# Exponentials split around a silu, a projection block loaded one stage earlier, and gate and query work moved within a hybrid decoder block

**Profiler page.** One profiled execution on the slowest core, in us unless ns is written; L12 is line 12 of the kernel. 1 busy time (PEld: TensorE's weight loads), 2 busy tenths in 40 slices (PEclk: granted clock), 3 DMA queues, 4 the chain that ended last, 5 costly groups with the idle time before them and its releaser, 6 DMA issues. The chain is left out here.

```text
span 949.5 us, 13513 instructions; the slowest of 8 cores (941.9 to 949.5 us)
## 1 busy us (share of the span) xinstructions
PE 788.2 (83%) x5096; PEld 562.0 (59%) x5096; DVE 580.5 (61%) x1270; ACT 271.7 (29%) x568; POOL 316.0 (33%) x313
## 2 busy tenths in 40 slices
PE   5999999999959879999897988777676767668776
PEld 4889889999958668888743863332222222223222
DVE  6636676679855657777643567473737474743435
ACT  5544434322235742322210233021212121111112
POOL 6613233210000055877500234424232343333330
PEclk9999999999988979999999898878787888887879
DMA  8016233332386611111859699999999999999995
GB/s 244 31 31 118 55 59 75 53 75 89 47 263 238 232 55 36 42 38 38 295 167 342 233 329 342 331 343 327 346 334 338 332 335 338 337 336 331 339 330 213
DMA packets 64487, 200.20 MB, mean 211 GB/s; under 512 B 31223, under 2 KB 37895, under 8 KB 46120
## 3 DMA queue, kind: packets, MB, share of 16 engines
q0 software_dynamic: 18736, 134.23, 41.6%
q1 hardware_dynamic: 36856, 62.90, 22.3%
q10 hardware_dynamic: 8832, 2.23, 1.1%
HBM read 193.79 MB, written 5.55 MB: 210 GB/s over the span
## 5 line engine op out<-in xcount | busy, mean ns | idle before, releaser
L1793 PE MATMUL peer_acc<-peer_rows,peer_diag 128*128 128x512 f32 x176 | 93.8, 694 | 34.5 <-ACT peer_diag L1847 34.5
L1793 PE MATMUL peer_acc<-vT,peer_diag 128*128 128x512 f32 x168 | 93.4, 707 | 34.7 <-ACT peer_diag L1847 34.7
L1793 PE MATMUL peer_acc<-kT,peer_diag 128*128 128x512 f32 x168 | 94.2, 713 | 33.2 <-ACT peer_diag L1847 33.2
L1793 PEld LDWEIGHTS peer_acc<-peer_rows,peer_diag 128*128 128x128 f32 x176 | 38.4, 223 | 89.7 <-issue 47.5
L1793 PEld LDWEIGHTS peer_acc<-vT,peer_diag 128*128 128x128 f32 x168 | 37.5, 229 | 89.0 <-issue 46.1
L1793 PEld LDWEIGHTS peer_acc<-kT,peer_diag 128*128 128x128 f32 x168 | 37.7, 231 | 87.4 <-issue 45.2
L1842 ACT ACTIVATE peer_gelu<-peer_hid 128x4 f32<-128x4 f32 (+2 forms) x36 | 7.4, 205 | 277.8 <-DVE vT L1925 98.5
L1925 DVE SCALAR_TENSOR_TENSOR vT<-vT,h_own 128x1024 f32<-128x1024 f32 x42 | 51.1, 1225 | 53.0 <-DMA vT<-in_peer_uv,peer_idx 53.0
L1925 DVE SCALAR_TENSOR_TENSOR peer_rows<-peer_rows,h_own 128x1024 f32<-128x1024 f32 x44 | 53.1, 1224 | 48.5 <-DMA peer_rows<-in_peer_uv,peer_idx 48.4
L1925 DVE SCALAR_TENSOR_TENSOR kT<-kT,h_own 128x1024 f32<-128x1024 f32 x42 | 51.1, 1224 | 49.5 <-DMA kT<-in_peer_uv,peer_idx 49.5
L1748 POOL DMA_INDIRECT vT<-in_peer_uv,peer_idx x42 | 49.3, 1173 | 86.3 <-PE peer_acc L1793 78.6
(11 more groups left out here) (409 smaller groups left out, 1487.5 us busy)
## 6 DMA issues: line engine op xcount, KB each, us to landing
own_wg<-in_w_gates SPq DMA_DIRECT2D x12, 1024.0 KB, 6.4
w_kv<-in_w_kv SPq DMA_DIRECT2D x15, 512.0 KB, 5.0
kT<-in_x SPq DMA_DIRECT2D x8, 512.0 KB, 9.9
vT<-in_w_branches SPq DMA_DIRECT2D x1, 4096.0 KB, 21.8
w_query<-in_w_query SPq DMA_DIRECT2D x4, 1024.0 KB, 21.0
w_own<-in_w_own SPq DMA_DIRECT2D x6, 512.0 KB, 8.0
a_skewed<-room ACTq DMA_DIRECT2D x8, 272.0 KB, 4.1
an<-a_skewed SPq DMA_DIRECT2D x17, 128.0 KB
```

The lines of the kernel that those rows point to most:

```text
L1793: return nc.tensor.matmul(ACC[:, c, :], DIAG[s % DIAGS][:], ROWS[s % RING][:, D + c * 512:D + (c + 1) * 512], start=False, stop=s == SLOTS ...
```

**Timings so far.**

| what | value |
|---|---|
| median of three runs | 951.38 us |
| the profiled execution's own time | 951.17 us |
| its span on the slowest core | 949.5 us (cores 941.9 to 949.5) |
| keys' stage, 20 to 262 us | TensorE busy 232.65 of 242.00 us, granted clock 0.99, DMA share 0.32 |
| own stage, 262 to 300 us | TensorE busy 28.66 of 38.00 us, clock 0.87, DMA share 0.82, 270 GB/s |
| own stage, 300 to 318 us | TensorE busy 15.66 of 18.00 us, clock 0.91, DMA share 0.43 |
| own stage, 318 to 334 us | TensorE busy 15.26 of 16.00 us, clock 1.00, DMA share 0.84, 306 GB/s |
| delta stage, 345 to 450 us | TensorE busy 99.65 of 105.00 us, ScalarE 29.40 us, clock 0.95 |

**Task.**

```python
def _hybrid_mixer(h, w_in, pool_w, pool_scale, ...):
    proj = jnp.einsum('bld,dn->bln', h, w_in)
    xp, qkv, z, b_logit, a_logit, gate_pool, gate_delta = jnp.split(proj, cuts, axis=-1)
    y_pool = _causal_multiscale_pool(xp, pool_w) * pool_scale
    y_a = jnp.einsum('blc,cd->bld', y_pool, w_br_pool)
    qkv = jax.nn.silu(_causal_depthwise_conv(qkv, conv_w))
    q, k, v = jnp.split(qkv, 3, axis=-1)
    q = _l2norm(to_heads(q)) * (DN_HEAD_DIM ** -0.5)
    k = _l2norm(to_heads(k))
    ...
    o = _gated_delta_rule_chunked(padt(q), padt(k), padt(v), padt(beta), padt(g))[:, pad:]
    o = o * lax.rsqrt(jnp.mean(jnp.square(o), axis=-1, keepdims=True) + RMS_EPS) * onorm_g
    o = o * jax.nn.silu(to_heads(z))
    y_b = jnp.einsum('blc,cd->bld', o.reshape(bsz, length, DN_WIDTH), w_br_delta)
    merged = jax.nn.sigmoid(gate_pool) * y_a + jax.nn.sigmoid(gate_delta) * y_b
    return jnp.einsum('bld,de->ble', merged, w_out)

def _gated_delta_rule_chunked(q, k, v, beta, g):
    ...
    gcum = jnp.cumsum(gch, axis=-1)
    diff = gcum[..., :, None] - gcum[..., None, :]
    decay = jnp.where(causal, jnp.exp(jnp.where(causal, diff, 0.0)), 0.0)
    a_mat = jnp.where(strict, jnp.einsum('nbhid,nbhjd->nbhij', kb, kc) * decay, 0.0)
    ...
    q_dec = qc * jnp.exp(gcum)[..., None]
```

**Change tried.** Of the three exponentials of a pair, two now stand ahead of the silu of the block before, the third behind it. The fourth own block (n = 3) is loaded in the keys' stage into the first buffer, as soon as the first own block's products have ended; the later blocks' buffers follow a table. Gate z, its splits and its turn come one projection later, and the first gate pieces are issued behind later blocks. The logarithm, sum and exponentials of the queries' factors move from the own stage's end into the delta stage, at the loads of chunks 5, 7, 9 and 11. The diff, without the lines that only declare the semaphores and buffers:

```diff
@@ -61,6 +61,7 @@
 PARTS_16 = (range(0, 6), range(6, 12), range(12, N_CHUNKS))
 KV_BUFS = 1
 DECAY_RING = 3
+OWN_SLOT = (0, 1, 2, 0, 1, 3, 2, 0, 1, 3, 2, 0)
 OWN_AHEAD = 2
 NH = D // 512
 EDGE = 4
@@ -442,6 +443,17 @@
     sp.dma_start(k[name][u][:], io[name][n].rearrange("p (b c) -> p b c", c=P)).then_inc(k[f"{name}_in"][u], 16)
 
 
+def load_own(sp, k, io, n):
+
+    u = OWN_SLOT[n]
+    sp.dma_start(k["w_own"][u][:], io["w_own"][n].rearrange("p (b c) -> p b c", c=P)).then_inc(k["w_own_in"][u], 16)
+
+
+def own_landed(n):
+
+    return 16 * OWN_SLOT[:n + 1].count(OWN_SLOT[n])
+
+
 def keys_values_phase(nc, k, io):
 
 
@@ -475,7 +487,7 @@
         pieces_left = lambda n: {0: (2,), 1: (1, 2)}.get(n, range(PIECES))
         consts_in, w_in = ph.sem("consts_in"), k["w_kv_in"]
         sig = {n: ph.sem(n) for n in ("setup", "wh", "wl", "mm", "y", "c", "silu", "ba_mm", "ba_rows", "ba_t", "ba_read", "a_act", "a_dve",
-                                      "g", "g_half", "consts", "sums", "ends", "exp", "g_parts", "gd", "d_raw", "e", "em", "gram_raw", "bk", "a1", "a", "rows")}
+                                      "g", "g_half", "consts", "sums", "ends", "exp", "g_parts", "gd", "d_raw", "e", "em", "gram_raw", "bk", "a1", "a", "rows", "own_mm")}
         zeroed, a_stored, gathered = ph.sem("zeroed"), ph.sem("a_stored"), ph.sem("gathered")
         own = ph.sem("dve_own")
         block = ph.block()
...
@@ -522,6 +534,8 @@
             for s in range(SLOTS_16):
                 for m in range(PAIRS):
                     sp.dma_start(blocks_of(io["z_skewed"], s, m), lanes(BZ, s, m)).then_inc(k["z_stored"], 16)
+            sp.wait_ge(sig["own_mm"], 1)
+            load_own(sp, k, io, OWN_AHEAD + 1)
 
         @block.gpsimd
         def _(pool):
@@ -623,7 +637,8 @@
                     for i in range(OWN_AHEAD):
                         pe.wait_ge(k["w_own_in"][i], 16)
                         for b in range(DB):
-                            nc.tensor.matmul(X[i][:, 0:WIN], k["w_own"][i][:, b, :], k["hT_win"][:, b, :], start=b == 0, stop=b == DB - 1)
+                            last = nc.tensor.matmul(X[i][:, 0:WIN], k["w_own"][i][:, b, :], k["hT_win"][:, b, :], start=b == 0, stop=b == DB - 1)
+                        last.then_inc(sig["own_mm"], 1)
                     break
                 for b in range(DB):
                     if n == 1 and b == 0:
@@ -672,6 +687,11 @@
             act.wait_ge(sig["ba_mm"], 1)
             nc.scalar.copy(ba[:, PAD + BOUNDS[PIECES - 1]:PAD + T], X[1][0:32, 0:size_of(PIECES - 1)]).then_inc(sig["ba_rows"], 1)
 
+            def exponentials(m, which):
+                for i in which:
+                    act.wait_ge(sig["d_raw"], SUBS * m + i + 1)
+                    exp(part(i), bank(decay_bank(m, i), i)).then_inc(sig["e"], 1)
+
             def rates():
                 act.wait_ge(consts_in, 16 * 6)
                 act.wait_ge(sig["ba_read"], 4)
@@ -692,20 +712,20 @@
                     store_a((n - 4) // 2)
                 if n == 0:
                     rates()
+                if n + 1 in decay_block:
+                    m = decay_block[n + 1]
+                    if m:
+                        act.wait_ge(a_stored, 32 * m)
+                    else:
+                        act.wait_ge(sig["ba_t"], 1)
+                    exponentials(m, range(SUBS - 1))
                 silu(n)
                 if n == 1:
                     act.wait_ge(sig["ends"], 3)
                     exp(ks[:], ks[:]).then_inc(sig["exp"], 1)
                     exp(CD[:].rearrange("p c h -> p (c h)"), X[0][:, 2 * NC:4 * NC]).then_inc(sig["exp"], 1)
                 if n + 1 in decay_block:
-                    m = decay_block[n + 1]
-                    if m:
-                        act.wait_ge(a_stored, 32 * m)
-                    else:
-                        act.wait_ge(sig["ba_t"], 1)
-                    for i in range(SUBS):
-                        act.wait_ge(sig["d_raw"], SUBS * m + i + 1)
-                        exp(part(i), bank(decay_bank(m, i), i)).then_inc(sig["e"], 1)
+                    exponentials(decay_block[n + 1], range(SUBS - 1, SUBS))
             n, u = N - 1, (N - 1) % 2
             act.wait_ge(sig["c"], n)
             for c in range(PIECES):
...
@@ -869,9 +889,9 @@
     Z_GROUPS = D // GATE
     PIECES_Z = Z_GROUPS * PARTS
     Z_SPLITS, ALL_SPLITS = Z_GROUPS * TURN, (Z_GROUPS + GATES) * TURN
-    load_at, Z_AT, TURN_AT = {4: 0, 6: 1, 8: 2}, 7, 9
+    load_at, Z_AT, TURN_AT = {6: 0, 7: 1, 9: 2}, 8, 10
     MIX_LAG = 4
-    SPLIT_AT = {5: (0, 1), 6: (2, 3), 9: (6, 7)}
+    SPLIT_AT = {6: (0, 1), 7: (2, 3), 10: (6, 7)}
     with Phase(nc, "own") as ph:
         k["w_own"] += [ph.sb(f"w{u}", [P, DB, P]) for u in range(AHEAD, BUFS)]
         k["w_own_in"] += [ph.sem(f"w_in{u}") for u in range(AHEAD, BUFS)]
...
         consts_in, w_in, g_in = ph.sem("consts_in"), k["w_own_in"], ph.sems("g_in", GBUFS)
         sig = {n: ph.sem(n) for n in ("h_hi", "h_lo", "g_hi", "g_lo", "mm", "gates", "taken", "conv", "silu", "sq", "ss", "ss_read", "scaled", "pooled", "mixed", "mixed_read", "sigmoid", "z_silu", "z_turned",
-                                      "setup", "ln", "ln_half", "factors", "lnq", "q_exp", "q_factors")}
+                                      "setup", "ln", "ln_half", "factors")}
         own = ph.sem("dve_own")
         block = ph.block()
         rows = lambda e: slice(e * CHUNK, (e + 1) * CHUNK)
...
             sp.dma_start(PW[:], io["pool_w"].rearrange("p (g c) -> p g c", g=POOL_GROUPS)).then_inc(consts_in, 16)
             sp.dma_start(scale[:], io["pool_scale"]).then_inc(consts_in, 16)
-            for n in range(AHEAD, BUFS):
-                load_block(sp, k, io, "w_own", n)
-            for n in range(BUFS, N):
-                if n - BUFS >= OWN_AHEAD:
-                    sp.wait_ge(sig["mm"], n - BUFS - OWN_AHEAD + 1)
-                load_block(sp, k, io, "w_own", n)
+            for n in range(AHEAD + 1, N):
+                held = max([m for m in range(n) if OWN_SLOT[m] == OWN_SLOT[n]], default=0)
+                if held >= OWN_AHEAD:
+                    sp.wait_ge(sig["mm"], held - OWN_AHEAD + 1)
+                load_own(sp, k, io, n)
...
@@ -974,10 +992,10 @@
                 last.then_inc(sig["z_turned"], 1)
 
             for n in range(OWN_AHEAD, N):
-                pe.wait_ge(w_in[n % BUFS], 16 * (n // BUFS + 1))
+                pe.wait_ge(w_in[OWN_SLOT[n]], own_landed(n))
                 pe.wait_ge(sig["taken"], n - 1)
                 for b in range(DB):
-                    last = nc.tensor.matmul(M[n % 2][:, 0:WIN], W[n % BUFS][:, b, :], k["hT_win"][:, b, :], start=b == 0, stop=b == DB - 1)
+                    last = nc.tensor.matmul(M[n % 2][:, 0:WIN], W[OWN_SLOT[n]][:, b, :], k["hT_win"][:, b, :], start=b == 0, stop=b == DB - 1)
                 last.then_inc(sig["mm"], 1)
                 if n == MIX_LAG:
                     pe.wait_ge(consts_in, 64)
...
@@ -1063,24 +1081,16 @@
                         gate_hi(s)
                 if n == 1:
                     nc.scalar.copy(h_hi[:], k["hT_win"][:, :, LEAD:]).then_inc(sig["h_hi"], 1)
-            for i in range(HEADS - 2, HEADS):
-                silu_q(i)
+            silu_q(HEADS - 2)
             for i in range(Z_SPLITS, Z_SPLITS + 2):
                 gate_hi(i)
+            silu_q(HEADS - 1)
             silu_z(1)
             for i in range(Z_SPLITS + 2, Z_SPLITS + SPLIT_BUFS):
                 gate_hi(i)
             for s in range(GATES * TURN):
                 if Z_SPLITS + s + SPLIT_BUFS < ALL_SPLITS:
                     gate_hi(Z_SPLITS + s + SPLIT_BUFS)
-                if s == LATE_Q:
-                    act.wait_ge(sig["ss_read"], 1)
-                    act.wait_ge(sig["setup"], 1)
-                    nc.scalar.activation(lnq[:], k["ssq"][:], ACT.Ln, bias=eps[:]).then_inc(sig["lnq"], 1)
-                if s == LATE_Q:
-                    act.wait_ge(sig["lnq"], 3)
-                    exp(eq[:], eq[:]).then_inc(sig["q_exp"], 1)
-                    exp(rq[:], lnq[:]).then_inc(sig["q_exp"], 1)
                 if s % TURN == TURN - 1:
                     g = s // TURN
                     act.wait_ge(sig["gates"], Z_SPLITS + s + 1)
@@ -1162,17 +1172,7 @@
                 gate_lo(Z_SPLITS + s)
                 if s == 4:
                     scale_z(1)
-                if s == GATES * TURN - 1:
-                    dve.wait_ge(sig["lnq"], 1)
-                    half(lnq).then_inc(sig["lnq"], 1)
-                    dve.wait_ge(sig["lnq"], 2)
-                    tt(eq[:], cum[:, FIRST_OWN:, :], lnq[:], ALU.add).then_inc(sig["lnq"], 1)
-                if s == GATES * TURN - 1:
-                    dve.wait_ge(sig["q_exp"], 2)
-                    for t in (eq, rq):
-                        nc.vector.tensor_scalar(t[:], t[:], HD ** -0.5, None, ALU.mult).then_inc(sig["q_factors"], 1)
             dve.wait_ge(sig["factors"], 2)
```

(25 more changed lines are left out.)

**Effect.** The kernel now needs 1.3% less time.

The changed kernel takes 937.97 us (median of 20 runs; the kernel before 950.19 us in its 20). The ratio is 0.9867, 95% interval 0.9853 to 0.9882, or 12.6 us less (950.19 × 0.0133). Some executions took some per cent longer, with a lower granted clock on part of the cores, and the ratios leave them out. The profiled execution has a span of 937.7 us on core 6, the slowest (927.4 to 937.7).

What follows compares the result with a forecast made beforehand. TensorE was taken to bound the keys' stage and nearly all of the own stage. The terms -5 - 6 - 1.7 + 1 = -11.7 us took 951.4 to 939.7 us, range 933 to 947.

Steps and rivals of the forecast that it cites:

- The exponentials: Keys' stage, four pair blocks: TensorE's 5.4 us of waits for the first exponential all go; counted as -5 us.
- the two more table loads of a pair: Keys' stage: two more loads per pair, 1.28 us each, fall where ScalarE otherwise waits for the convolution.
- The own stage: Own stage: fourth block loaded ahead, gate z one projection later, gate pieces behind the blocks; -6 us in sum.
- block waits of 4.1, 3.7 and 1.3 us: Own stage: TensorE's waits for the fourth, eighth and a third block, all taken away.
- 1.8 coming back: Own stage: fifth block needed at about 266.7 us, its load landing near 268.5, so some 1.8 us of wait returns.
- 1 us given back to the gate pieces: Own stage: 1 us of the saving is lost where the gate pieces' transfers limit the stream.
- the wait of 3.70 us for the eighth: Own stage: TensorE waits 3.70 us for the eighth block behind a gate piece; counted as saved.
- The queries' factors: Own stage's end: without Ln, exponentials and table loads the last sigmoid ends near 339.7 us; -1.7 us.
- The 1 us of cost in the delta stage: Delta stage: two or three table loads of 1.28 us among ScalarE's copies cost about 1 us.
- The strongest way to the other side: Gate pieces' transfers already set the own stage's end, and added table loads delay copies; gives 954 us.
- The 4 us that added table loads were to cost: Within the strongest way to the other side: table loads delay copies for delta chain and keys' silu by some 4 us.

**Why the prediction was right.**

The main cause of the measured 12.6 us (ratio 0.9867) is that waits of TensorE went from stages in which it is the bound, in three parts that add within the noise: with the exponentials alone moved the kernel took 0.9942 of its time, with the own stage's edits alone 0.9954, with the queries' factors alone 0.9982, and the product is 0.9879 for the measured 0.9867. The prediction was 939.7 us, 11.7 less than 951.4, and the sum held, in part by luck: in the own stage terms that were wrong made up for each other. The terms one by one, as averages over the eight cores where nothing else is said:

**The exponentials, forecast -5 us: right.** TensorE's waits of 5.4 us for the bank that the first exponential reads went, and the next stage began 5.6 us earlier; with this edit alone it began 5.9 us earlier. With only the first exponential of each pair moved the waits were gone as well, at a ratio of 0.9932 (0.9899 to 0.9965), so the bank was the cause. The forecast that the two more table loads of a pair fall in idle time held: the trace has each load at 1.28 us, ahead of data that ScalarE waits for anyway. The Trainium skill, "ScalarE: Activation LUTs", section "What ACT_TABLE_LOAD costs", has 1,283 ns for the load, with which the trace agrees, and a drain of about 1,380 ns beside it, of which nothing shows here: in the kernel before, on core 4, a load begins at 124.69 us, right at the end of the activation before it (123.63 + 1.05), and the exponential behind it at 125.99 us. There was one cost that the prediction did not name. On four of eight cores ScalarE now waited for the next weight block, 2.4 to 3.6 us in all, and on these four TensorE waited 1.8 to 2.3 us for VectorE; in the kernel before no core waited over 0.5 us for such a block. The kernel after on core 0:

```profile
147.78 9.34 SPq L443 DMA_DIRECT2D w_kv<-in_w_kv  x2
...
154.43 1.05 ACT L666 CAST wh<-w_kv 128x1024 fp32r<-128x1024 f32 x1 [2.58 <-DMA w_kv<-in_w_kv]
...
157.44 3.98 DVE L758 SCALAR_TENSOR_TENSOR conv<-kv_y,kv_taps,conv 128x1040 f32<-128x1040 f32 x3
...
163.56 0.63 PE L619 MATMUL kv_x<-kT 128*64 128x64 f32 x14 [2.28 <-DVE room L772]
```

The cast waits 2.58 us for the block, the convolution and the weighing behind it start late, and TensorE waits 2.28 us for a bank that the weighing holds. In the kernel before, on the same core, no cast waited for its weight block. On average 1.0 us of the 5.4 came back this way; TensorE's busy time in this stage was also 1.1 us lower (230.9 for 232.0 us), which makes up the 5.6, and why it was lower is open.

**The own stage, forecast -6 us: the sum nearly held, its terms did not.** With the own stage's edits alone the stage was 5.2 us shorter, and in the changed kernel 7.0 us, of which 1.6 are the queries' factors. The prediction took away block waits of 4.1, 3.7 and 1.3 us with 1.8 coming back: 7.3 us, with 1 us given back to the gate pieces. Measured, block waits fell from 6.8 to 4.8 us, by 2.0 only, and between the slowest cores from 9.1 to 5.6. One half of the step came true: the wait for the fourth block (4.7 us on average) became one for the fifth of 2.5 us, on the slowest core 1.72 us for the 1.8 forecast. The other half, on the later blocks, failed: the wait of 3.70 us for the eighth, which the prediction read on the slowest core, had no equal on the other seven (1.8 us at most), and behind the fifth block the waits were 2.1 us on average before the change and 2.3 us after it. The 1 us given back to the gate pieces does not show at TensorE on average: in the changed kernel with the last query's silu put back at its old place, the split waits other than the one described next were 1.0 us, as before the change. They grew to 1.7 us with the new place of that silu only, alone as well as in the changed kernel.

The rest came from two terms that the prediction did not have. One is the granted clock: TensorE's busy time in the stage fell by 2.2 us for the same products, and the clock over the stage rose from 0.94 to 0.98. In the kernel before, on the slowest core, the 16 products behind the waits of 4.06 and 3.70 us took 3.62 and 4.21 us where they take 2.23 at the higher clock. The other is the last query's silu and square, which now stand behind two gate splits; the prediction read past this line of the diff. Before, ScalarE stood in the square's wait for sums of TensorE while the splits that TensorE needed next stood behind it, and TensorE idled 1.90 us; that wait is on every core of every trace with the old order and on none with the new one. Alone the new order shortened the own stage by 2.0 us, and undone alone it lengthened it by 2.3 us (part of that is clock, too). The early fourth block and the later gate z together are worth about 3 us (72.6 us of own stage with both undone, 69.5 with both), and each stands in for the other: 70.3 us with only the early load, 71.0 us with only the later gate z. Each of these lengths is an average over the cores of one execution, which in one of three cases that could be checked was 2 us off; so the sizes of about 2 and 3 us are rough, and the order of the last three is not shown.

**The queries' factors, forecast -1.7 us and +1 us: the first right, the second wrong.** Without the Ln and exponentials among the last sigmoids, TensorE's wait ahead of the delta stage fell from 3.1 to 1.5 us, and the edit alone gave 0.9982, 1.7 us. The 1 us of cost in the delta stage did not appear: the stretch from there to the query projection took 182.2 us for 182.9. The prediction priced table loads of 1.28 us as if they were on the path, on an engine that was busy 29.40 of 105 us there.

**The strongest way to the other side,** the gate pieces' transfers setting the own stage's end, did not come about: the own stage's edits alone shortened it by 5.2 us. Its mechanism is there in part: ScalarE's waits for gate pieces grew from 4.3 to 5.3 us, and late in the stage, on the slowest core, it waits 3.12 us for one gate piece in the kernel after, where the split waits still sum to 2.8 us. The 4 us that added table loads were to cost in the keys' and delta stages did not appear; both became shorter.

So the misses partly cancelled: the fall of the block waits was put at 7.3 us and was 2.0 on average (3.5 between the slowest cores), the table loads at 1 us and cost nothing that shows, while clock and silu order were not counted at all.

**What to carry to other kernels.**

In this kernel a wait of the bounding engine cost its length and, on most cores, what its clock lost behind it (2.2 us of busy time beside 4.8 us of idle time in the own stage); count both. Here a load brought forward moved a long wait to the next block and made it shorter, but did not remove it. Read such waits on all cores before they are put into a sum: the slowest core's 3.70 us for one block stood on that core alone. Look for an in-order engine that stands in a wait for its consumer while the consumer's next operand is queued behind it: moving one such instruction past two others was worth about 2 us. When two edits aim at the same waits, undo each alone and both together, since each undone alone can look worthless, and check what a single trace can tell on a kernel that should show no difference.

**What the hardware showed that was not expected.**

The granted clock can fall behind pauses of 2 us, and behind the same pause it falls on one core and not on another. In the kernel before, core 4 (stretch, busy times, clock, DMA share, GB/s):

```profile
262.30:264.40 2.10, 2.10 (x16) 1.93 (x16) 1.34 (x5) 0.93 (x1) 0.00 (x0) 1.00 0.29 41
...
268.50:271.70 3.20, 3.19 (x16) 3.20 (x17) 0.00 (x0) 0.00 (x0) 0.00 (x0) 0.60 1.04 347
...
284.25:288.00 3.75, 3.75 (x15) 3.75 (x16) 2.13 (x2) 0.68 (x1) 0.00 (x0) 0.50 0.97 343
...
314.20:316.80 2.60, 2.60 (x6) 2.06 (x7) 2.59 (x3) 1.86 (x2) 0.00 (x0) 0.50 0.38 47
```

Behind 4.06 us of idling the clock was mostly at the lower level (0.50 is 1.2 GHz, 1.00 is 2.4), behind 3.70 us and behind 1.90 us wholly; ahead of the last pause TensorE had done only one-column products for about a microsecond. That pause, of 1.89 or 1.90 us, was the same on all eight cores, and the clock over the 2.6 us behind it was 0.50 on three of them, 0.59 to 0.76 on four and 1.00 on core 6. Behind the changed kernel's waits of 1.72, 1.74 and 2.10 us on core 6, which came between whole blocks' products, the clock was 1.00; but on core 5 a block's products behind a wait of 1.84 us took 2.97 us, not 2.23. The Trainium skill, "TensorE: Matmul & The Clock Gate", section "Part 1: The HAM clock gate", names these two levels, with the lower one as the state of an idle engine; the rows agree with it in the levels, 0.50 and 1.00.

A logarithm and the exponential behind it took two table loads, at 335.76 and 337.38 us in the kernel before. The Trainium skill, "ScalarE: Activation LUTs", section "Table sets: the hidden batching unit", has one set with both functions and counts one load; the trace has two, and the measurement decides.

The weight block's transfers differ from core to core and between executions. In the keys' stage their median from issue to landing was 3.7 to 4.9 us by core in the kernel before and 3.7 to 4.8 us in the kernel after; on core 0 it was 3.7 us (3.4 to 4.8) and 4.7 us (3.6 to 6.6). The slowest one is what a core waits for: the block that the cast above waited for was issued at 147.78 us and read at 154.43 us.
